# A hybrid encoder block in float32: VectorE transposes for the second norm of two blocks, and output-projection weight halves kept in HBM

## What was changed

Three things are changed. The `t2` transposes of blocks 0 and 1 move from TensorE (128x128 matmuls with the identity) to VectorE: for each step of two tiles, sixteen transposes, each of which turns the 32x32 blocks of a 32-partition band of 256 elements and writes them into another band of the PSUM banks. The halves of the eight "o" units of block 0 are stored to HBM and loaded for blocks 1 to 3, as the input projection's are. The second weight unit is split after the fourth tile of the first block's `t1` and not after the eighth.

```diff
 SPLIT_NO = {}
 for _n, _s in enumerate(UNITS):
-    if _s[1] == 0 or _s[0] == "o":
+    if _s[1] == 0:
         SPLIT_NO[_n] = len(SPLIT_NO)
 N_SPLIT = len(SPLIT_NO)
-KEPT_UNITS = [n for n in SPLIT_NO if UNITS[n][0] != "o"]
...
-    return 32 * sum(i in KEPT_UNITS for i in range(n % RING, n + 1, RING))
+    return 32 * sum(i in SPLIT_NO for i in range(n % RING, n + 1, RING))
...
-                if n - 2 in KEPT_UNITS:
+                if n - 2 in SPLIT_NO:
                     m, slot = SPLIT_NO[n - 2], (n - 2) % RING
                     sp.wait_ge(S["split_lo"], m + 1)
...
-                if n - RING in KEPT_UNITS:
+                if n - RING in SPLIT_NO:
                     sp.wait_ge(w_kept[slot], halves_kept(n - RING))
...
             def t2(a, j):                              # TensorE
+                if a < NB - 2:
+
+                    return
                 for dt in (2 * j, 2 * j + 1):
                     if dt >= t2_lag(a):
                         pe.wait_ge(S["h2_copied"], KT * a + dt - t2_lag(a) + 1)
-                    elif a + 2 < NB:
-                        pe.wait_ge(S["p_copied"], 4 * (a + 2) + dt + 1)
                     elif a + 1 < NB:
...
-                if n - RING in KEPT_UNITS:             # ScalarE, split
+                if n - RING in SPLIT_NO:
...
-                    if a == 0 and i == KT - 1:         # ScalarE, t1, and the same on VectorE
+                    if a == 0 and i == 3:
                         split(1)
...
+            def t2(a, j):                              # VectorE
+                if a >= NB - 2:
+
+                    return
+
+                if j:
+                    dve.wait_ge(S["h2_copied"], KT * a + 2 * j)
+                else:
+                    dve.wait_ge(S["p_copied"], 4 * (a + 2) + 2)
+                    dve.wait_ge(S["xs2"], NT * a + NT)
+                src = rows[a][:, :, 2 * j * P:(2 * j + 2) * P].rearrange("p t (e c) -> p e t c", e=2)
+                b = t2_bank(a, 0)
+                dst = ps[:, b:b + 2, :].rearrange("p e (t c) -> p e t c", t=NT)
+                for m in range(4):
+                    for n in range(4):
+                        tr = v.transpose(dst[32 * n:32 * n + 32, :, :, 32 * m:32 * m + 32],
+                                         src[32 * m:32 * m + 32, :, :, 32 * n:32 * n + 32])
+                tr.then_inc(S["turned2"], 2)
...
-                      n2sc=n2sc, first_weights=first_weights, va=va, va3=va3))
+                      n2sc=n2sc, t2=t2, first_weights=first_weights, va=va, va3=va3))
```

More of the change, by code:

```diff
@@ L1557, in t1 @@
                     turned(a, i)
-                    if a == 0 and i == KT - 1:
+                    if a == 0 and i == 3:
                         split(1)
```

## The program it belongs to

```python
def reference(x, norm1_g, w_in, q_norm_g, k_norm_g, attn_sinks, pool_w, pool_b, pool_scale,
              w_out, norm2_g, w_up, conv_w, conv_b, w_down):      # x: (1, 2048, 1024) float32
    h = rms_norm(x, norm1_g)
    q, k, v, p = split(h @ w_in)                 # 512 | 128 | 128 | 512 columns
    a = sliding_window_sink_attention(rms_norm(q), rms_norm(k), v, sinks)
    m = multiscale_pool(p, pool_w, pool_b, pool_scale)
    x = x + concatenate([a, m], -1) @ w_out      # (1024, 1024)
    h2 = rms_norm(x, norm2_g)
    return x + conv_glu(h2, w_up, conv_w, conv_b, w_down)   # up 1024 -> 2*2816, conv(3), SiLU gate, down 2816 -> 1024
```

## The kernel as it stood

| | before |
|---|---|
| time, median of 3 runs | 1779.94 us (1777.8 to 1780.89) |
| profiled execution | 1777.87 us, span 1776.1 us |
| PE busy | 1755.0 us (99%) |
| PE weight loads busy | 1462.4 us (82%) |
| DVE busy | 1334.2 us (75%) |
| ACT busy | 805.2 us (45%) |
| POOL busy | 241.1 us (14%) |
| HBM read / written | 249.93 MB / 70.25 MB |
| granted TensorE clock | 1.0 |

### Its profile

The page is one execution under the profiler, slowest core; times in us unless marked ns, Lnnn a source line. Parts: engine busy times, 40 slices in busy tenths (PEclk is TensorE's granted clock), DMA queues, the critical chain, the costliest instruction groups (busy, mean ns, idle before and its releaser), DMA issues.

```text
span 1776.1 us, 23434 instructions
## 1 busy us (share of the span) xinstructions
PE 1755.0 (99%) x8490; PEld 1462.4 (82%) x8490; DVE 1334.2 (75%) x1796; ACT 805.2 (45%) x1437; POOL 241.1 (14%) x270
## 2 busy tenths in 40 slices
PE   7999999999999999999999999999999999999999
PEld 6888888888878888888888888888888888888887
DVE  5645634535779999999998998998998777865874
ACT  4554544534755444444454444444444433333321
POOL 1213212202110000000000000000003022220210
PEclk9999999999999999999999999999999999999999
DMA  8563383484445523423366223223227999976884
GB/s 313 224 229 108 105 318 111 166 290 155 164 170 181 204 84 116 145 83 95 119 241 221 72 83 96 71 84 95 72 83 245 337 339 334 310 254 209 304 286 131
DMA packets 211555, 321.73 MB, mean 181 GB/s; under 512 B 13737, under 2 KB 106097, under 8 KB 211441
## 3 DMA queue, kind: packets, MB, share of 16 engines
q1 hardware_dynamic: 192014, 267.75, 45.1%
q10 hardware_dynamic: 19427, 52.49, 7.6%
HBM read 249.93 MB, written 70.25 MB: 180 GB/s over the span
## 4 chain that ended last, share of the span: by engine, by line
PE 89%; DVE 4%; DMA 3%; ACT 2%; issue 1%; SPq 1%; POOL 0%; ACTq 0%; DVEq 0%; POOLq 0%
PE ps L810 28%; PE ps L812 28%; PE ps L811 28%; DMA rw<-in_w_up_dram 1%; PE ps L969 1%; PE ps L993 1%; DVE wv L1745 1%; PE ps L980 1%; PE ps L1033 1%; DMA raw<-in_w_out_dram 1%; DMA raw<-in_w_in_dram 1%; DVE hT_lo L1564 0%; DMA gT_d<-cb 0%; DVE va_lo L1788 0%; POOL ss_q L2043 0%
## 5 line engine op out<-in xcount | busy, mean ns | idle before, releaser
L810 PE MATMUL ps<-va_hi,wv 128*128 128x512 f32 x1232 | 479.9, 390 | 1.4 <-DVE va_lo L1751 0.8
L811 PE MATMUL ps<-va_lo,wv 128*128 128x512 f32 x1232 | 479.3, 389 | 0.0
L812 PE MATMUL ps<-va_hi,wv 128*128 128x512 f32 x1232 | 479.3, 389 | 0.0
L810 PEld LDWEIGHTS ps<-va_hi,wv 128*128 128x128 f32 x1232 | 231.3, 188 | 51.1 <-issue 2.3
L812 PEld LDWEIGHTS ps<-va_hi,wv 128*128 128x128 f32 x1232 | 231.3, 188 | 48.2
L811 PEld LDWEIGHTS ps<-va_lo,wv 128*128 128x128 f32 x1232 | 231.3, 188 | 47.9
L810 PE MATMUL ps<-dt_hi,ds_hi 128*128 128x512 f32 x616 | 239.6, 389 | 0.0
L811 PE MATMUL ps<-dt_lo,ds_hi 128*128 128x512 f32 x616 | 239.6, 389 | 0.0
L812 PE MATMUL ps<-dt_hi,ds_lo 128*128 128x512 f32 x616 | 239.6, 389 | 0.0
L1838 DVE SCALAR_TENSOR_TENSOR cb<-ub,cst,cb 128x1024 f32<-128x1024 f32 x176 | 220.8, 1298 | 9.7 <-ACT cb L1357 9.7
L1357 ACT ACTIVATE cb<-ub,cst 128x1024 f32<-128x1024 f32 x88 | 108.9, 1244 | 142.6 <-DVE ub L1893 86.3
(11 more groups left out here) (170 smaller groups left out, 2844.5 us busy)
## 6 DMA issues: line engine op xcount, KB each, us to landing
dg<-gT_d SPq DMA_DIRECT2D x264, 256.0 KB, 5.3
rw<-in_w_up_dram SPq DMA_DIRECT2D x84, 512.0 KB, 5.0
dw<-in_w_down_dram SPq DMA_DIRECT2D x132, 256.0 KB, 5.4
gT_d<-cb ACTq DMA_DIRECT2D x44, 512.0 KB, 2.6
raw<-in_w_out_dram SPq DMA_DIRECT2D x32, 512.0 KB, 4.1
w_hi<-wA_d SPq DMA_DIRECT2D x30, 512.0 KB, 3.3
w_lo<-wA_d SPq DMA_DIRECT2D x30, 512.0 KB, 4.8
n<-in_x_dram SPq DMA_DIRECT2D x16, 512.0 KB, 8.0
```

The lines of the kernel that those rows point to most:

```text
L810: pe.matmul(out_ap, l_hi, r_hi, start=first, stop=False, skip_group_check=True)
L811: pe.matmul(out_ap, l_hi, r_lo, start=False, stop=False, skip_group_check=True)
L812: return pe.matmul(out_ap, l_lo, r_hi, start=False, stop=last, skip_group_check=True)
```

## Expected

The prediction took TensorE to bound the kernel. Two blocks, each 7.4 us late after TensorE's savings, made +14.8 us, with less splitting near 0 and traffic and earlier split 0 to +1: 1794 us, range 1782 to 1809.

## Timing with the edit

The changed kernel takes 1815.26 us (median of 4 runs, 1814.53 to 1815.69) against 1779.05 us for the kernel before (median of 4): 36.2 us slower, a ratio of 1.02 with a 95% interval of 1.0187 to 1.0212.

The account below looks back on a forecast made before the run.

Parts of the forecast that it names:

- Slower, by a chain of VectorE's transposes and ScalarE's copies: In two blocks, four transpose-and-copy steps delay the "kv" unit and pooling product; slower by over 0.2% given chance 0.84.
- What TensorE saves: Eight steps of eight transposes leave TensorE, each holding it 0.79 us from start to start: 6.3 us saved.
- The step that failed: On VectorE, each 256-element transpose was priced at 0.33 to 0.34 us, so sixteen make 5.3 us a step.
- 14.8 us predicted: Total net loss: each of two blocks ends up 7.4 us late after what TensorE saved.
- 31.5 us were predicted: Block's stretch from first VectorE transpose, startable at 236.1, to the last copies at 267.6, which the pooling product needs.
- The wait of the "kv" unit: ScalarE copies the last "pin" unit only after step 0's copies at 242.7, so "kv" waits about 2 us.
- The second step that failed: TensorE's matmuls behind the waits: the prediction had no term for a clock change and gave it no size.
- Less splitting, more traffic, the earlier split: Freeing VectorE and ScalarE of 24 operations each: near 0; more HBM traffic and the earlier split: 0 to +1.
- The way to the other side: If a VectorE transpose takes 0.18 us, steps fit beside units: about 1775 us; faster by over 0.2% given chance 0.08.

## Afterwards

### Why the prediction was wrong: right way and right path, a transpose priced too low, and the clock left out

The main cause: moving the transposes of the second norm's rows to VectorE puts four steps of sixteen small instructions, 7.5 us each, in a chain with ScalarE's copies, beside units of TensorE that take 5.5 us. TensorE waits 5.0 to 5.3 us for the copy of the last "pin" unit and 12 to 13 us ahead of the pooling product, in each of two blocks: 35.5 us of waits for 6.3 us of transposes saved. With the transposes on VectorE and nothing else changed the kernel took 39.1 us more than before (1819.64 against 1780.55 us); with everything else changed and the transposes on TensorE it took 1779.29, which is no difference (ratio 0.9985 to 1.0003).

Point by point:

- **Slower, by a chain of VectorE's transposes and ScalarE's copies, for which first the "kv" unit and then the pooling product wait.** Right. TensorE waits at these two places, and the last step, which stands behind the keys' norm, sets the start of the pooling product. With that product moved one 5.45 us unit later, the two long waits fell from 25.2 to 13.6 us and 10.6 us of the loss went away.
- **What TensorE saves: 6.3 us, by the distance between starts.** Right: ahead of the first "kv" unit of block 2 one matmul starts 1.02 us after the last where a step stands between them (240.38 and 241.40 us in the kernel before) and 0.23 us after it where none does (237.52 and 237.75 in the changed kernel), so a step holds TensorE for 0.79 us. By their busy time of 0.27 us each they would have looked like 17 us.
- **The step that failed: 0.33 to 0.34 us for a transpose of 256 elements a lane.** This figure was taken from a tensor_tensor operation of 256 elements that is followed by the next instruction after 0.34 us. The transpose takes 0.469 us, so a step is 7.5 us and not 5.3. Sixteen transposes of half the length measure 5.36 us a step, and with them the kernel was 16.7 us slower than before, against the 14.8 us predicted. That the two are so close is in part luck, as this kernel also lost time to the low clock (granted 0.50 from 262 to 270 us), which the prediction did not have. With the full length the loss is 36.2 us. The mechanism was right and this term was mis-sized by 2.2 us a step. Four steps of it, 8.8 us, are nearly all of what was missed between the first transpose and the pooling product of a block: 31.5 us were predicted, and it took 41.0. The wait of the "kv" unit was predicted as 2 us by the same term and was 5.0 to 5.3.
- **The second step that failed: TensorE's clock was taken as constant.** It was put into the prediction nowhere, which prices it at nothing. The clock is granted 1.0 all through the kernel before. In the long gaps TensorE stood still for 12 to 13 us, the granted clock fell to 0.5 (1.2 GHz of 2.4), and the matmuls behind them started 0.43 us apart instead of 0.23 until it rose again, 5.3 us later in block 2 and 6.1 in block 3. With the gaps filled by extra matmuls the clock stayed at 1.0 and the two stretches behind the gaps were 2.54 and 2.55 us shorter. That is 5.1 us of the loss. The total of that run was not clearly lower, as other stretches were longer by about as much, so this part rests on the trace and not on the kernel's time. The 14.8 us predicted, 17.6 for the eight longer steps and 5.1 for the clock add up to 37.5, against the 36.2 measured. The Trainium skill, in "TensorE: Matmul & The Clock Gate" under "Wait — 56ns, not 53.3ns?", gives 426.7 ns between matmuls of 512 columns at the low clock and 215.7 ns at the high one; the trace agrees for the first (0.43 us) and shows 0.23 for the second.
- **Less splitting, more traffic, the earlier split: about 0.** Right: with nothing else changed the kernel took 1779.29 us against 1780.55, while VectorE and ScalarE were busy for 31.5 and 23.3 us less in the first 585 us and TensorE as long as before (567.68 and 567.76 us).
- **The way to the other side: at 0.18 us a transpose nearly no wait would be left.** The transpose takes 0.469 us. With eight full transposes a step in place of sixteen, 3.74 us a step, the kernel was still 8.8 us slower: even half of the work, below the length of a unit, leaves a wait of 3.5 us behind the keys' norm, and the clock falls there too. A step of 2.9 us, as 0.18 us a transpose would make it, was not run.

The loss can also be followed along the start of the pooling product in the two traces. It stands 14.7 us later than before in block 2 and 33.8 us later in block 3 (417.49 against 383.67); 2.5 us of low clock behind that and 1.0 us more in the feed-forward part give 37.3, the difference of the two spans (1813.4 less 1776.1).

The Trainium skill, in "VectorE: DVE Perf Modes", says under "The three transpose paths" that VectorE turns blocks of 32x32 only, and under "Rules for kernel authors" to use TensorE for a 128x128 transpose if its result may go to PSUM. This case agrees: eight 128x128 transposes cost TensorE 0.79 us and VectorE 7.5 us.

### What to carry to other kernels

Price an operation that the trace does not have by its own kind if it can be had, and otherwise with a fixed part an instruction and a part an element; sixteen small instructions carry the fixed part sixteen times. Work moved off the engine that sets the pace has to fit into the time between its input and the next thing that the pacing engine needs, behind every other thing that stands there in its new engine's order, and not merely into that engine's idle share: VectorE was 41% idle in the first 585 us of the kernel before, and the chain was still too long. Where TensorE is made to wait for several microseconds, add the slower matmuls behind the gap to the price.

### What the runs showed of the hardware

- A VectorE transpose of a 32-partition band from SBUF into PSUM, float32, takes 0.335 us for 128 elements a lane and 0.469 us for 256, back to back: by these two sizes, 0.20 us fixed and 1.05 ns an element. A tensor_tensor of 128 partitions starts the next instruction after 0.34 us at 256 elements and 0.61 us at 512, which is the same 1.05 ns an element but only 0.07 us fixed. The Trainium skill, in "Vector Engine (DVE) Microarchitecture Reference", section 3.8, calls the transpose "Pipelined to sustain one element per cycle per lane"; the trace agrees in so far as an element costs the transpose no more than it costs a tensor_tensor, and the fixed part comes on top in each instruction. Each of these transposes works on 32 of the 128 partitions.
- How long TensorE stood still does not by itself say what clock it finds behind a gap of about 3 us. With eight transposes a step, the first matmul behind a gap of 3.52 us was at the low clock, and behind one of 3.67 us the first three matmuls started 0.31 and 0.28 us apart before the spacing became 0.43. With the shorter transposes, the matmuls behind a gap of 3.25 us stayed at the high clock (granted 1.0 from 243 to 250 us), while behind one of 2.92 us, which ended at 376.0 us, the clock fell 1.2 us later and the matmuls of 256 columns started 0.21 us apart and not 0.12 until 380.5 us.
